# Three PSUM pairs in block 1's feed-forward, an output projection opened as four products, and another order of first loads

**Profile.** One profiled execution on the slowest core, in us unless ns is written; L12 is line 12 of the kernel. 1 busy time (PEld: TensorE's weight loads), 2 busy tenths in 40 slices (PEclk: granted clock), 3 DMA queues, 4 the chain that ended last, 5 costly groups with the idle time before them and its releaser, 6 DMA issues. The chain is left out here.

```text
span 3198.1 us, 32831 instructions
## 1 busy us (share of the span) xinstructions
PE 2861.7 (89%) x12732; PEld 2301.1 (72%) x12732; DVE 2229.7 (70%) x2950; ACT 1344.6 (42%) x1674; POOL 131.2 (4%) x196
## 2 busy tenths in 40 slices
PE   2679989858899999999978998889998999999999
PEld 2558768746677777777766886667776888888887
DVE  5858577647679989977786667776755556555656
ACT  2333243223544444444455444554435444443443
POOL 0010111010000000000001001110000000000000
PEclk9889989879899999999999999999999999999999
DMA  8886476568577777767746886656854555555554
GB/s 322 344 304 223 152 244 210 175 224 305 190 252 245 253 254 252 249 244 269 265 161 238 327 299 226 205 185 235 317 198 147 195 186 184 186 183 191 185 185 148
DMA packets 140251, 732.21 MB, mean 229 GB/s; under 512 B 17408, under 2 KB 19264, under 8 KB 78784
## 3 DMA queue, kind: packets, MB, share of 16 engines
q1 hardware_dynamic: 73248, 505.05, 43.3%
q10 hardware_dynamic: 56416, 189.23, 17.5%
q0 software_dynamic: 10432, 35.83, 3.5%
HBM read 708.57 MB, written 21.47 MB: 228 GB/s over the span
## 5 line engine op out<-in xcount | busy, mean ns | idle before, releaser
L2459 DVE TENSOR_TENSOR w_lo<-raw,w_hi 128x1024 fp32r<-128x1024 f32 (+1 forms) x880 | 1069.5, 1222 | 620.1 <-ACT w_hi L2195 614.4
L2195 ACT ACTIVATE w_hi<-raw 128x1024 fp32r<-128x1024 f32 (+1 forms) x880 | 921.3, 1056 | 947.0 <-PE psum L1875 905.1
L1873 PE MATMUL psum<-w_hi,act_a_hi 128*128 128x512 f32 (+1 forms) x2016 | 836.7, 415 | 106.2 <-DVE w_lo L2459 50.2
L1874 PE MATMUL psum<-w_lo,act_a_hi 128*128 128x512 f32 (+1 forms) x2016 | 814.8, 404 | 0.0
L1875 PE MATMUL psum<-w_hi,act_a_lo 128*128 128x512 f32 (+1 forms) x2016 | 813.0, 403 | 0.0
L1873 PEld LDWEIGHTS psum<-w_hi,act_a_hi 128*128 128x128 f32 x2016 | 392.8, 195 | 202.8 <-issue 58.8
L1875 PEld LDWEIGHTS psum<-w_hi,act_a_lo 128*128 128x128 f32 x2016 | 392.2, 195 | 92.6
L1874 PEld LDWEIGHTS psum<-w_lo,act_a_hi 128*128 128x128 f32 x2016 | 393.3, 195 | 84.3
L1873 PE MATMUL psum<-w_hi,act_b_hi 128*128 128x512 f32 x640 | 265.0, 414 | 5.8 <-DVE w_lo L2459 5.8
L1874 PE MATMUL psum<-w_lo,act_b_hi 128*128 128x512 f32 x640 | 257.1, 402 | 0.0
L1875 PE MATMUL psum<-w_hi,act_b_lo 128*128 128x512 f32 x640 | 256.8, 401 | 0.0
(11 more groups left out here) (437 smaller groups left out, 2739.8 us busy)
## 6 DMA issues: line engine op xcount, KB each, us to landing
raw<-w_ff SPq DMA_DIRECT2D x128, 1024.0 KB, 4.8
mod_raw<-w_mod ACTq DMA_DIRECT2D x192, 512.0 KB, 5.5
raw<-w_ffn_up SPq DMA_DIRECT2D x88, 1024.0 KB, 6.7
raw<-w_in SPq DMA_DIRECT2D x80, 1024.0 KB, 6.4
mod_raw<-w_ada ACTq DMA_DIRECT2D x128, 512.0 KB, 5.0
raw<-w_ffn_down SPq DMA_DIRECT2D x44, 1024.0 KB, 6.7
raw<-w_in_moba SPq DMA_DIRECT2D x24, 1024.0 KB, 6.0
x_res<-w_ada SPq DMA_DIRECT2D x16, 1024.0 KB, 7.1
```

What stands on the lines that cost most here:

```text
L1873: e.matmul(out, act.hi[:, k0 + k, rows], hi[:, k, :], start=first and k == 0, stop=False)
L1874: e.matmul(out, act.hi[:, k0 + k, rows], lo[:, k, :], start=False, stop=False)
L2195: e.activation(hi, src, ACT.Copy).then_inc(s.w_hi, 1)
L2459: return e.tensor_tensor(out, a, b, op)
```

**Old kernel.**

- time before, median of 3 runs: 3198.91 us (3193.53 to 3199.27)
- the profiled execution's own time: 3199.87 us
- its span: 3198.1 us
- TensorE busy (PE): 2861.7 us, 89%
- VectorE busy (DVE): 2229.7 us, 70%
- ScalarE busy (ACT): 1344.6 us, 42%
- GpSimd busy (POOL): 131.2 us, 4%
- mean granted TensorE clock: 0.953
- read from memory, written: 708.57 MB, 21.47 MB

**Computes.**

```python
def first_block(x, c, w_in, w_out, ...):
    c_act = jax.nn.silu(c)
    mod = (c_act @ w_ada[l] + b_ada[l])[:, None, :]
    sh1, sc1, g1, sh2, sc2, g2 = jnp.split(mod, 6, axis=-1)
    h = rms_norm(x, norm_mix[l]) * (1.0 + sc1) + sh1
    x = x + g1 * hybrid_mixer(h, w_in[l], w_out[l], ...)   # retention, RWKV-7, MoBA
    h = rms_norm(x, norm_ffn[l]) * (1.0 + sc2) + sh2
    x = x + g2 * conv_glu_ffn(h, w_ffn_up[l], ffn_conv_w[l], ffn_conv_b[l], w_ffn_down[l])
    return rms_norm(x, norm_final)

def hybrid_mixer(h, w_in, w_out, ...):
    proj = h @ w_in
    ...                                   # 4 retention heads, 8 RWKV heads, 8 attention heads
    mixed = jnp.concatenate([ret_out, rwkv_out, moba_out], axis=-1)   # 512 + 512 + 1024 columns
    return mixed @ w_out                  # 2048 x 2048

def conv_glu_ffn(h, w_up, conv_w, conv_b, w_down):
    u = h @ w_up                          # 2048 -> 2 * 5632
    up = jnp.pad(u, ((0, 0), (CONV_WIDTH - 1, 0), (0, 0)))
    u = sum(conv_w[j] * up[:, j:j + S] for j in range(CONV_WIDTH)) + conv_b
    val, gate = jnp.split(u, 2, axis=-1)
    return (jax.nn.silu(gate) * val) @ w_down
```

**Change tried.** Five things change together. The first loads: the small vectors come through ScalarE's queue and not SyncE's, the first three weight blocks are asked for right behind the first four rows of `w_ada`, the sums of squares and the first two norm pairs are planned behind the first rows' reductions (steps 2, 4 and 5) and not ahead of them, and the RWKV masks are loaded after the first three products. Retention no longer asks `need` for its buffers when it is set up, but waits for them step by step. The output projection is opened: three products hold three pairs (the third is banks 4 and 5, taken from the spare ones), and go through the mixers' parts in the order attention, RWKV, retention; the fourth follows; attention's result is asked for first and the others ahead of the group that uses them. The slots through which the mixers' results come back are tiles of the two RWKV units and no longer the staging, so the first four also ask for both RWKV results. In block 1's feed-forward banks 4 and 5 are a third rotating pair (two single banks are left), and the four down products of a group stand two behind each of the next group's up products. The modulation stream's period is 5 there (4 before), 3 in block 2's first six products (4), and 5 after them (4).

```diff
+    def remove(self, n):
+
+        points = self.free[-n:]
+        assert None not in points
+        del self.banks[-n:], self.free[-n:]
+        return points
...
-    step("constants", loads=[(col[name], ins[f"{name}_cols"]) for name in names]
-         + [(mod_b["ada"][:, :], ins["b_ada_cols"]), (mod_b["mod"][:, :], ins["b_mod_2_cols"])],
-         ident=ins["const_ident"])
+    step("constants", loads=[(mod_b["ada"][:, :], ins["b_ada_cols"]), (mod_b["mod"][:, :], ins["b_mod_2_cols"])]
...
     def emptied(turn):
-        if turn == 2:
+        if turn == 2 and len(pairs.banks) == 2:
...
-    W.add(ins["w_out"], range(4), [1, 2, 3, 0])
+    for k in (2, 3, 1, 0):
+        W.add(ins["w_out"], range(3), [k])
+    W.add(ins["w_out"], [3], [2, 3, 1, 0])
     for g in range(FF_G):
-        W.add(ins["w_ffn_up"], [g, FF_G + g], k_full)
-        if g:
-            W.add(ins["w_ffn_down"], range(4), [g - 1])
+        for half in range(2):
+            W.add(ins["w_ffn_up"], [half * FF_G + g], k_full)
+            if g:
+                W.add(ins["w_ffn_down"], [2 * half, 2 * half + 1], [g - 1])
     W.add(ins["w_ffn_down"], range(4), [FF_G - 1])
...
-    for n in range(D // NW):
-        summed = square_sums(rows, 0, n, rows_in)
-    r = inverse_rms(0, summed)
...
+        W.load_ahead()
         places = [rows[:, :, p * PART_KT * P:(p + 1) * PART_KT * P] for p in range(KT // PART_KT)]
         for i, (part, k) in enumerate(tiles):
             qd, n = k // quarter, i % len(slots)
-            if i % (2 * quarter) == 0:
+            if i == 2:
+                for j in range(D // NW):
+                    summed = square_sums(rows, 0, j, rows_in)
+                root = inverse_rms_steps(0, summed)
+                next(root)
+            if i == 4:
+                next(root)
+                r = next(root)
+            if i % (2 * quarter) == (5 if qd == 0 else 0):
                 turns = []
...
-    step("rw_tables", free=[], loads=[(m.masks[name], ins[f"const_{name}"]) for name in mask_names]
-         + [(m.sum_chunk, ins["const_rw_sum_chunk"])])
...
-    def retention(pair, buffer, parked, start):
+    def retention(pair, buffer, parked):
+        while f"big{pair}" not in tok:
+            yield
+        start = tok[f"big{pair}"]
...
-    def opened(act, plans):
-        held = [pairs.take(), pairs.take(), (psum[:, 4:6, :], never, 2)]
-        n_parts = KT // PART_KT
-        for quarter in range(4):
-            need(f"quarter{quarter}")
-            for (banks, free, turn), (width, dst, c0) in zip(held, plans):
-                for part in range(quarter * n_parts // 4, (quarter + 1) * n_parts // 4):
+    def opened(act, widths, third_free, groups, before_group, finish):
+        held = [pairs.take(), pairs.take(), (psum[:, 4:6, :], None, 2)]
+        parts_of = [part for parts in groups for part in parts]
+        for g, parts in enumerate(groups):
+            before_group(g)
+            for n, ((banks, free, turn), width) in enumerate(zip(held, widths)):
+                for part in parts:
                     hi, lo, landed, at = W.take()
                     for t in range(TT):
                         step("products", t=t, out=banks[:, t, 0:width], act=act, k0=part * PART_KT, hi=hi, lo=lo,
-                             landed=landed, ready=act.ready[part], free=free, first=part == 0, last=part == n_parts - 1)
+                             landed=landed, ready=act.ready[part], free=third_free if turn == 2 else [free],
+                             first=part == parts_of[0], last=part == parts_of[-1])
                         if t == TT - 1:
                             done = tick(s.part_used)
                             W.taken(at, done)
                             act.free[part] = done
                         advance()
-                if quarter == 3:
-                    epilogue, stored = park.to(dst, c0, width)
-                    epilogue(banks, done, turn)
-                    rw_parked.append(stored[0])
-                    if len(rw_parked) == 1:
-                        stream(rwkv_codes(rw_parked[0]), 2, 1)
+                if g == len(groups) - 1:
+                    finish(n, banks, done, turn)
     rw_rows = [a[1:, :] for a in proj_rw]
-    opened(act_a, [(RW_CODES, [proj_codes[1:, :]], 0), (NW, rw_rows, 0), (NW, rw_rows, QC)])
+    def park_first(n, banks, done, turn):
+        dst, c0, width = (([proj_codes[1:, :]], 0, RW_CODES), (rw_rows, 0, NW), (rw_rows, QC, NW))[n]
+        epilogue, stored = park.to(dst, c0, width)
+        epilogue(banks, done, turn)
+        rw_parked.append(stored[0])
+        if n == 0:
+            stream(rwkv_codes(rw_parked[0]), 2, 1)
+    opened(act_a, [RW_CODES, NW, NW], [never], [(0, 1), (2, 3), (4, 5), (6, 7)],
+           lambda quarter: need(f"quarter{quarter}"), park_first)
+    step("rw_tables", free=rw_start, loads=[(m.masks[name], ins[f"const_{name}"]) for name in mask_names]
+         + [(m.sum_chunk, ins["const_rw_sum_chunk"])])
     rw_parked.append(park.product(act_a, rw_rows, 2 * QC))
...
-        stream(retention(pair, rw_big[pair], ret_parked, need(f"big{pair}")), 2, pair)
-
...
+    mix_slots = [(unit[j][:, 0:PART_KT, :], q) for q, unit in enumerate(rw_units) for j in range(3)]
+    mix_free, mix_turn = {}, [0]
 
     def take_mixed(key, pairs_of):
         stored = need(key)
         for pair in pairs_of:
-            at, k0 = pair % 4, pair * PART_KT
+            at, k0 = mix_turn[0] % len(mix_slots), pair * PART_KT
+            mix_turn[0] += 1
+            slot, q = mix_slots[at]
+            free = mix_free[at] if at in mix_free else need(f"rwkv{q}")
             loaded, rounded = tick(s.mix_in[at], 16), tick(s.mix_hi)
             done = tick(s.mix_lo_v)
-            step("take_mixed", at=at, src=mixed_t[:, k0:k0 + PART_KT, :], free=mix_free[at], stored=stored,
+            step("take_mixed", at=at, slot=slot, src=mixed_t[:, k0:k0 + PART_KT, :], free=free, stored=stored,
                  loaded=loaded, hi=act_a.hi[:, k0:k0 + 2, :], lo=act_a.lo[:, k0:k0 + 2, :],
                  act_free=act_a.free[pair], rounded=rounded)
             act_a.ready[pair] = done
-            mix_free[at] = [done]
-
-    for key, pairs_of in (("rwkv0", (2,)), ("rwkv1", (3,)), ("moba", (4, 5, 6, 7))):
-        take_mixed(key, pairs_of)
...
-        def after_mixers():
-            take_mixed("ret0", (0,))
-            take_mixed("ret1", (1,))
-            mix_scope.close()
-            done = [act_a.ready[0], act_a.ready[1]]
-            step("x_load", rows=x_res[:, :, :], src=as_tiles(ins["x"]), free=done)
-            return residual_buffers(scope, "g1", tick(s.x_in, 16), done)
-
-        x_summed = residual_product(act_a, 2, after_mixers, [2, 3, 4, 5, 6, 7, 0, 1])
+        held, last = [], []
+
+        def mixers_done(group):
+            if group == 0:
+                take_mixed("moba", (4, 5, 6, 7))
+            elif group == 2:
+                take_mixed("rwkv0", (2,))
+                take_mixed("rwkv1", (3,))
+            elif group == 3:
+                take_mixed("ret0", (0,))
+                take_mixed("ret1", (1,))
+                mix_scope.close()
+                done = [act_a.ready[0], act_a.ready[1]]
+                step("x_load", rows=x_res[:, :, :], src=as_tiles(ins["x"]), free=done)
+                held.extend(residual_buffers(scope, "g1", tick(s.x_in, 16), done))
+
+        opened(act_a, [NW, NW, NW], spare.remove(2), [(4, 5), (6, 7), (2, 3), (0, 1)], mixers_done,
+               lambda n, banks, done, turn: residual_epilogue(n, 2, held, last)(banks, done, turn))
+        product(act_a, KT, NW, residual_epilogue(3, 2, held, last), [4, 5, 6, 7, 2, 3, 0, 1])
+        x_summed = last[0]
...
-    def down(g, y, g_act, first, finish_x):
-        for n in range(D // NW):
+    def down(g, y, g_act, first, finish_x, parts=range(D // NW)):
+        for n in parts:
...
-        mods[1] = 4
+        mods[1] = 5
         normed_activation(x_res, 2, "ffn", act_a, y[:, 0, :], [x_done])
         glu = {"u_free": x_done, "free": x_done}
+        pairs.add([psum[:, 4:6, :]], spare.remove(2))
...
             product(act_a, KT, NW, up_epilogue(g, False))
+            if g:
+                down(g - 1, y, g_act, g == 1, None, (0, 1))
             product(act_a, KT, NW, up_epilogue(g, True))
             if g == FF_G - 1:
                 tok["up_done"] = True
             if g == FF_G - 2:
                 gate["row"], gate["in"] = gate_row(scope, "g2", x_done)
             if g:
-                down(g - 1, y, g_act, g == 1, None)
+                down(g - 1, y, g_act, g == 1, None, (2, 3))
             if g == FF_G - 2:
                 stream(context_steps(scope, fence), 2)
         flush()
...
+        spare.add([psum[:, 4, :], psum[:, 5, :]], pairs.remove(1)[0])
...
+    mods[1] = 3
     qkv_parked = [park.product(act_b, [proj2], j * NW) for j in range(6)]
+    mods[1] = 5
```

(64 more changed lines are left out.)

**Forecast.** The prediction took TensorE to set the pace in block 1's feed-forward, waits on the mixers' chains to hold 600 to 720 us, and transfers the start. Gains of 25 + 17 + 6 = 48 us gave 3151 us, range 3118 to 3182.

**After the run.** Faster: a run takes 1.5% less time than it did.

| | before | after |
|---|---|---|
| time, median of 4 runs each | 3198.35 us (3193.53 to 3199.27) | 3150.84 us (3146.83 to 3153.68) |
| ratio of after to before, 95% interval | | 0.9854 (0.9836 to 0.9871) |
| span of the profiled execution | 3198.1 us | 3145.0 us |
| TensorE busy | 2861.7 us | 2841.7 us |
| mean granted TensorE clock | 0.953 | 0.962 |

The kernel is 47.5 us faster. No work went away: the number of instructions on each engine and the bytes moved are the same, and VectorE's busy time nearly so (2229.7 and 2226.7 us). The traces are compared stretch by stretch, between marks that both have.

A forecast was written before the change was run, and what follows sets the result against it.

The forecast's parts named there:

- A third pair and shorter runs of down products take 25 us off the feed-forward: Block 1's feed-forward: a third PSUM pair and halved down-product runs remove about 25 of 26.8 us waiting for accumulations.
- The waits for split weights stay: Block 1's feed-forward: TensorE's 14.0 us of waits for split weights remain, as VectorE is busy 148 of 160 us.
- Twelve parts of the output projection move ahead of retention's result, at most 34 us, and the slower chains take half: Output projection: 12 parts of 2.8 us moved forward, at most 34 us; interleaved chains on two single banks leave 17 us.
- The first rows free their slots 8 us earlier, worth 6 us: Kernel start: the new order frees the w_ada rows' slots 8 us earlier in a transfer-bound stretch, counted as 6 us.
- The rows put off to block 2 cost nothing: Block 2: the modulation rows put off by the slower stream fit there at no cost.

**Why the prediction was right, and where its steps were not.**

**The main cause.** The kernel gains most in block 1's feed-forward: with the third pair, the order of the down products and the pace of the modulation stream all put back, it took 3179.6 us against 3143.9 us beside it on the same chip, 35.7 us. In the traces of these two the feed-forward is 31.1 us longer: TensorE is busy 13.2 us more for the same matmuls, and idle 17.9 us more. What comes back is one kind of stall, the wait for the accumulation of a down product (ff_y): 31.3 us in 14 waits, where the changed kernel's trace has 0.2 us of them. The waits for split weights shrink meanwhile, from 29.8 to 11.0 us. This is the kernel before, from its timeline (most matmuls, the weight loads, ScalarE and the 0.08 us reads of sums left out):

```profile
1003.43 0.39 PE L1875 MATMUL psum<-w_hi,g_lo 128*128 128x512 f32 x1
1003.57 1.22 DVE L2459 TENSOR_TENSOR ff_y<-ff_y,psum 128x1024 f32<-128x1024 f32 x1
...
1004.94 0.47 PE L1873 MATMUL psum<-w_hi,g_hi 128*128 128x512 f32 x1 [1.12 <-DVE ff_y L2459]
...
1009.33 1.22 DVE L2459 TENSOR_TENSOR w_lo<-raw,w_hi 128x1024 fp32r<-128x1024 f32 x1
...
1010.36 0.39 PE L1875 MATMUL psum<-w_hi,g_lo 128*128 128x512 f32 x1
1010.47 1.28 DVE L2483 CUSTOM_DVE_ANT_0 mod_rest<-mod_raw,c_rows,mod_b_mod 128x1024 f32<-128x1024 f32 x1
1011.67 1.28 DVE L2483 CUSTOM_DVE_ANT_0 mod_raw<-mod_raw,c_rows,mod_b_mod 128x1024 f32<-128x1024 f32 x1
1012.88 1.22 DVE L2459 TENSOR_TENSOR ff_y<-ff_y,psum 128x1024 f32<-128x1024 f32 x1
...
1014.24 0.77 PE L1873 MATMUL psum<-w_hi,g_hi 128*128 128x512 f32 x1 [3.49 <-DVE ff_y L2459]
1014.80 0.63 PE L1874 MATMUL psum<-w_lo,g_hi 128*128 128x512 f32 x1
1015.23 0.63 PE L1875 MATMUL psum<-w_hi,g_lo 128*128 128x512 f32 x1
...
1019.50 0.58 PE L1873 MATMUL psum<-w_hi,g_hi 128*128 128x512 f32 x1
```

The last matmul of a down product starts at 1010.36. The next product wants the other pair of PSUM banks, whose own last matmul started at 1003.43 and which the ff_y instruction at 1012.88 empties. VectorE runs its steps in the planned order: between the two it accumulated the product before, split weights and made the next activation, and last came two reductions of the modulation stream (one row of weights for two vectors, 2.4 us). The matmul that waited 3.49 us is followed by others that start 0.43 us apart until 1019.07, where before the wait they stood 0.23 us apart: the granted clock is 0.51 from 1016 to 1020 us, the lower of its two levels (1.2 and 2.4 GHz). The section "Wait — 56ns, not 53.3ns?" of the Trainium skill's page "TensorE: Matmul & The Clock Gate" gives 426.7 ns from start to start of 512 columns at the lower level, which this trace agrees with. So a stall of 3.49 us cost about 6: 5.26 us for the twelve matmuls from 1014.24 to 1019.50, less twelve times 0.23, is 2.5 us more.

**"A third pair and shorter runs of down products take 25 us off the feed-forward": the sum held, the cause named did not.** From its first activation to its last down matmul the feed-forward lost 23.8 us in the traces (851.0 and 827.2). But with two pairs alone put back the kernel took 3151.4 us, with the down products in one run alone 3148.4 us, both as fast as the changed kernel's 3150.8; with both it took 13.3 us more than the changed kernel beside it. They are substitutes. Two short products between long ones hardly need a third pair, and four in a row over three pairs don't wait either. The prediction named the two side by side and didn't say that either would do. The pace of the modulation stream (a reduction every 5 ticks in place of every 4) was counted as nothing and is the largest term: 22.4 us where pair and order are old, 5.5 us where they are new, of which the second isn't clear of the noise. With pair and order old, VectorE spent 53.6 us on reductions between the last matmul of a down product and its accumulation at the new pace, summed over the first 40 of 44 products, and 85.2 us at the old one; TensorE's waits for these accumulations were 22.7 and 31.3 us. In the kernel before the same sum is 71.0 us at the same old pace, as the reductions fall on other places; this fits that its feed-forward is 8.9 us shorter than with all three put back, but was not tried apart. Nor was it tried that a period of 4 ticks falls on the same place of every run of 16 ticks, where one of 5 wanders.

The section "Optimization Strategy" of the Trainium skill's page "Perfetto Trace Analysis" says that the same gap, repeated, can mean too little SBUF or PSUM. These runs agree by half: more PSUM ended the waits, and so, all but 7.1 us, did another order of work on the old banks.

**"The waits for split weights stay": wrong, they grew,** from 17.1 to 29.9 us over the same work. Total us, times and longest us of TensorE's waits over the whole feed-forward, before (from 809.3 us) and after (from 783.4 us):

```profile
PE psum L1873 <- DVE ff_y L2459: 27.3, 13, 3.5
PE psum L1873 <- DVE w_lo L2459: 17.1, 5, 7.0
```

```profile
PE psum L1914 <- DVE w_lo L2504: 29.9, 13, 6.7
```

What made up for it was not in the sum at all, the clock. The groups of down matmuls over the same stretches read, as count, busy us, mean ns, idle us before them:

```profile
L1873 PE MATMUL psum<-w_hi,g_hi 128*128 128x512 f32 x352 | 149.7, 425 | 35.1 <-DVE ff_y L2459 27.3 <-DVE w_lo L2459 7.6 <-DVE ff_y L2777 0.2
L1874 PE MATMUL psum<-w_lo,g_hi 128*128 128x512 f32 x352 | 144.9, 412 | 0.0
```

```profile
L1914 PE MATMUL psum<-w_hi,g_hi 128*128 128x512 f32 x352 | 145.6, 414 | 6.7 <-DVE w_lo L2504 6.7
L1915 PE MATMUL psum<-w_lo,g_hi 128*128 128x512 f32 x352 | 140.8, 400 | 0.0
```

Their mean falls from 425 to 414 and from 412 to 400 ns. Busy times of the whole stretch, PE first, and the granted clock before the last two numbers:

```profile
809.30:1660.90 851.60, 792.61 (x3403) 634.21 (x3404) 700.19 (x923) 396.61 (x470) 12.96 (x11) 0.97 0.69 243
```

```profile
783.40:1611.00 827.60, 781.21 (x3401) 626.77 (x3402) 669.23 (x873) 397.06 (x470) 12.42 (x10) 0.98 0.66 234
```

TensorE's busy time falls by 11.4 us and its idle time by 12.6, from 59.0 to 46.4. So about half of the gain is the same matmuls run at a higher mean clock. In a second trace of the changed kernel the busy time was 785.2 us, so the share of the clock is a third to a half.

**"Twelve parts of the output projection move ahead of retention's result, at most 34 us, and the slower chains take half": right in mechanism and size.** With the old output projection alone put back the kernel took 18.9 us more by the medians, which come from different chips, and 13 to 20 us by the ratios to the kernel before. The marks are the last mixers' result and the first activation of the feed-forward, in VectorE's timeline, before and after:

```profile
706.83 0.69 DVE L2459 TENSOR_TENSOR act_a_lo<-staging_mix,act_a_hi 128x512 fp32r<-128x512 f32 x1 [1.34 <-ACT act_a_hi L2340]
...
809.32 0.69 DVE L2459 TENSOR_TENSOR act_a_lo<-ff_y,act_a_hi 128x512 fp32r<-128x512 f32 x1 [2.44 <-ACT act_a_hi L2228]
```

```profile
714.10 0.68 DVE L2504 TENSOR_TENSOR act_a_lo<-rw_prev,act_a_hi 128x512 fp32r<-128x512 f32 x1
...
783.41 0.69 DVE L2504 TENSOR_TENSOR act_a_lo<-ff_y,act_a_hi 128x512 fp32r<-128x512 f32 x1 [2.44 <-ACT act_a_hi L2273]
```

From retention's result to the feed-forward it was 102.5 us and is 69.3: 33.2 us less, where 34 were counted. TensorE runs 176 matmuls there and not 319, 143 fewer where twelve parts are 144, and is busy 33.7 us less. From the first w_out load (601.4 and 593.4 us) to that result it was 105.4 and is 120.7: the chains take 15.3 us longer. How much of this is the two banks fewer, and how much the products now between their steps, was not tried apart. The busy times of these stretches show the trade, 62.5 of 105.4 us before and 93.8 of 120.1 after:

```profile
601.40:706.80 105.40, 62.53 (x247) 47.83 (x247) 63.85 (x120) 30.61 (x42) 14.14 (x23) 0.77 0.60 208
```

```profile
593.40:713.50 120.10, 93.84 (x380) 73.06 (x379) 86.40 (x148) 43.70 (x54) 14.15 (x23) 0.86 0.75 264
```

**"The first rows free their slots 8 us earlier, worth 6 us": seen in the trace, not in the time.** The first matmul of a product starts at 53.6 to 54.2 us in all nine traces with the new start, and at 60.5 and 60.2 us in the two with the order of loads of before; the first load of w_out comes at 585.8 to 598.9 us in the nine and at 601.4 and 602.6 in the two. But with the old start put back the timed median was 3148.4 us, 2.4 us below that of the changed kernel, with runs from 3142.9 to 3167.3 us. What these 7 us are worth at the end stays open. The start isn't as good as its idea: `x` is issued at 4.24 us and not at 0.75, behind the small vectors, and by then rows and weights are asked for ahead of it on the other queue. The rows of transfers over the first 60 us, before and after (size of one, us from issue to landing):

```profile
rows_in<-x ACTq DMA_DIRECT2D x1, 2048.0 KB, 8.7
```

```profile
rows_in<-x ACTq DMA_DIRECT2D x1, 2048.0 KB, 22.3
```

From its issue to its landing it takes 13.6 us longer, and VectorE, which must make the inverse root before the third row, stands 10.8 us.

**"The rows put off to block 2 cost nothing": right, as far as these traces can tell.** From the last down matmul to the end it was 1537.8 us and is 1534.4, and the other kernels with the new pace lie between 1534.3 and 1539.8. With the pace alone put back it was 1541.1 us.

In sum, 25 + 17 + 6 = 48 us met 47.5 in the timed runs, 53.1 between the two traced ones and 54.4 between the medians of a second set on another chip. The agreement to half a microsecond is luck. By the traces the terms are 23.8 for 25, 17.9 for 17 and 8.0 for 6, with 3.4 us behind the feed-forward that were counted as nothing. The output projection was right; the feed-forward had the right size for another reason than the one given, as the pace was left out, and of pair and order either alone would have done; the start's part isn't shown in the timed runs.

**What to carry to other kernels.**

Before adding a buffer for a bank that is freed late, look at what stands ahead of the freeing instruction in its engine's order: spreading the short products did here what the buffer did, undoing either of the two alone cost nothing that shows, and pacing the side work was worth more than both together once they were undone. Changes that remove the same wait must be undone together to be valued: here pair, order and pace one at a time cost 0.5, -2.5 and 5.5 us, none clear of the intervals, and all three 35.7. And end a stretch at a piece of work and not at a load: a load's issue moved by 7 us against the work here when only the order of products changed. Count a stall of TensorE with the slow matmuls behind it, and where a result arrives late, count the work that can be moved ahead of it, then take off what that does to the chain.

**What the runs showed of the hardware.**

- A stall of 3.49 us was followed by five microseconds of matmuls at 0.43 us instead of 0.23, while behind a wait of 1.12 us at 1004.94 us in the same trace they stayed at 0.23. Between the kernels before and after, TensorE's busy time in the feed-forward fell by 11.4 us for the same matmuls, at a mean granted clock of 0.97 and 0.98.
- The same instructions up to the first w_out load took from 588.1 to 595.7 us in kernels that differ only behind it, with 598.9 and 585.8 as extremes. One trace of each doesn't settle this stretch to better than some 6 us, and timed medians of 4 or 5 runs spread as much: third pair and order of the down products, both put back, cost 6.6 us in one set and 13.3 in the next. The whole feed-forward repeats better: 827.2 and 828.8 us in two traces of one kernel, 839.3 and 841.2 in two of another.
